# Moving the clearing of the Toeplitz tile ahead of the rotation tables, and three input shifts ahead of the last B transposes

### What is the reference?

```python
dt = jnp.exp(log_dt)[:, None]
lr = jnp.exp(a_re * dt) * jnp.cos(a_im * dt)
li = jnp.exp(a_re * dt) * jnp.sin(a_im * dt)
...
bur = jnp.einsum('blgc,gpc->lbgp', u, bbr)      # bui likewise; x0 enters at step 0
_, _, xr, xi = lax.associative_scan(s5_combine, (ar, ai, bur, bui), axis=0)
y = einsum('lbgp,gcp->blgc', xr, c_re) - einsum('lbgp,gcp->blgc', xi, c_im)
y = y.reshape(bt, l, D_MODEL) + d * n
```

### What was edited?

The memset of `toep` and its wait for `c_copied` move in GpSimd's queue from the middle of the table loop to a place ahead of the wait for the last MLP products and of all table work; GpSimd's own wait for the memset goes. On TensorE the first three `shifted` move ahead of `b_turned(12)`.

```diff
             pool.wait_ge(s5_zero, 3)
+            pool.wait_ge(c_copied, 20)
+            pool.memset(arena[:, to0:to0 + SB * 128], 0.0).then_inc(toep_zero, 1)
+
             for i in range(8):
                 pool.wait_ge(main_ready, g.of[("down", 0, i, 3)][2])
...
             while n < JP:
-                if n == 8:
-                    pool.wait_ge(c_copied, 20)
-                    pool.memset(arena[:, to0:to0 + SB * 128], 0.0).then_inc(toep_zero, 1)
-                    pool.wait_ge(toep_zero, 1)
...
+            for i in range(3):
+                shifted(i)
             b_turned(12)
             keep_busy(bank(("BT", 13))[:, 0:T], 3)
             b_turned(13)
-            for i in range(3):
-                shifted(i)
             sumsq_part(3, 7)
```

### Where does the old version spend its time?

How to read it: one execution, slowest core, us unless ns; L and a number is a source line. 1 busy time by engine, 2 the same in 40 slices (tenths; PEclk the granted TensorE clock), 3 DMA queues, 4 the chain that set the end, 5 groups by cost and what they waited for, 6 DMA issues and landing times.

```text
span 984.6 us, 17683 instructions
## 1 busy us (share of the span) xinstructions
PE 945.4 (96%) x6795; PEld 869.4 (88%) x6795; DVE 632.5 (64%) x1140; ACT 474.1 (48%) x834; POOL 133.3 (14%) x220
## 2 busy tenths in 40 slices
PE   6999999989988999999999989999999999999997
PEld 6998478777886689999999967799999999999997
DVE  5653897788885379956674654795766666443453
ACT  6433465664453347744343455235666655433353
POOL 3420141000123300000002289000000000000000
PEclk9999999999999899999999999967999999999999
DMA  8580032321347725444444400500444444433431
GB/s 323 195 316 19 26 91 87 108 75 39 100 145 228 272 89 212 171 161 156 161 166 172 171 1 2 225 1 1 153 172 166 157 156 166 166 156 155 152 142 49
DMA packets 34485, 135.42 MB, mean 138 GB/s; under 512 B 5273, under 2 KB 17433, under 8 KB 21858
## 3 DMA queue, kind: packets, MB, share of 16 engines
q1 hardware_dynamic: 28370, 117.37, 33.1%
q0 software_dynamic: 6032, 16.92, 5.0%
HBM read 130.11 MB, written 4.17 MB: 136 GB/s over the span
## 4 chain that ended last, share of the span: by engine, by line
PE 79%; DVE 10%; issue 4%; POOL 3%; ACT 2%; DMA 1%; POOLq 1%; SPq 0%; DVEq 0%; ACTq 0%
PE ps L903 19%; PE ps L905 18%; PE ps L904 18%; PE ps L935 5%; POOL arena L802 2%; PE ps L1451 1%; PE ps L1108 1%; PE ps L1110 1%; PE ps L1109 1%; PE ps L1459 1%; PE ps L1468 1%; POOLq L726 1%; PE ps L1467 1%; PE ps L1031 1%; PE ps L1429 1%
## 5 line engine op out<-in xcount | busy, mean ns | idle before, releaser
L905 PE MATMUL ps<-a2hi_split,ring_split 128*128 128x288 f32 x512 | 150.5, 294 | 0.0
L905 PEld LDWEIGHTS ps<-a2hi_split,ring_split 128*128 128x128 f32 x512 | 96.4, 188 | 0.0
L903 PE MATMUL ps<-nhi_split,hi_split 128*128 128x288 f32 x320 | 95.1, 297 | 0.1
L905 PE MATMUL ps<-nhi_split,ring_split 128*128 128x288 f32 x320 | 94.1, 294 | 0.0
L1993 DVE TENSOR_TENSOR ring_split<-ring,hi_split 128x2048 fp32r<-128x2048 f32 x36 | 82.2, 2285 | 17.4 <-ACT hi_split L1563 17.4
L1563 ACT ACTIVATE hi_split<-ring 128x2048 fp32r<-128x2048 f32 x36 | 68.7, 1910 | 31.2 <-PE ps L905 22.7
L1108 PE MATMUL ps<-sq_split,hT_split 128*128 128x288 f32 (+1 forms) x256 | 78.0, 305 | 5.7 <-DVE pages_lo_split L2165 3.3
L903 PE MATMUL ps<-up_nhi_split,up_hi_split 128*128 128x288 f32 x256 | 76.2, 298 | 0.1
L903 PE MATMUL ps<-a2hi_split,hi_split 128*128 128x288 f32 x256 | 75.8, 296 | 0.0
L904 PE MATMUL ps<-up_lo_split,up_hi_split 128*128 128x288 f32 x256 | 75.5, 295 | 0.0
L904 PE MATMUL ps<-up_lo_split,hi_split 128*128 128x288 f32 x256 | 75.5, 295 | 0.0
(11 more groups left out here) (430 smaller groups left out, 2609.9 us busy)
## 6 DMA issues: line engine op xcount, KB each, us to landing
ring<-in_stream SPq DMA_DIRECT2D x96, 1024.0 KB, 4.9
arena<-in_ckvT SPq DMA_DIRECT2D x64, 128.0 KB, 2.1
arena<-in_ckv POOLq DMA_DIRECT2D x26, 128.0 KB, 3.0
ring<-in_ckv POOLq DMA_DIRECT2D x21, 128.0 KB, 2.4
arena<-in_wu POOLq DMA_DIRECT2D x1, 2240.0 KB, 10.1
arena<-in_ckv SPq DMA_DIRECT2D x17, 128.0 KB, 2.9
arena<-in_s POOLq DMA_DIRECT2D x4, 512.0 KB, 4.8
out_gla_s<-arena POOLq DMA_DIRECT2D x4, 512.0 KB, 3.4
```

Source lines behind the costliest of these rows:

```text
L903: pe.matmul(ps[:, 0:T], wh[:, k, col:col + P], xh, start=first and k == which[0], stop=False)
L905: mm = pe.matmul(ps[:, 0:T], wl[:, k, col:col + P], xh, start=False, stop=last and k == which[-1])
```

### What were the times without the change?

| | before |
|---|---|
| median of 3 runs | 974.06 us (973.59 to 986.61) |
| profiled execution, its own time | 986.61 us |
| its span | 984.6 us |
| PE busy | 945.4 us (96%) |
| DVE busy | 632.5 us (64%) |
| ACT busy | 474.1 us (48%) |
| POOL busy | 133.3 us (14%) |
| chain that ended last | PE 79%, DVE 10%, issue 4%, POOL 3% |

### What did the forecast say?

TensorE was taken to set the pace through the gate stage, then VectorE's chain, which needs GpSimd's tables. 974.06 + 7 to 9 (delay) + 12.5 (fallen clock) = 993.5 to 995.5; predicted 994 us, range 979 to 1002.

### Did it help?

The edit cost 3.0% of the run time.

| | before | after |
|---|---|---|
| median | 973.83 us (4 runs, 973.02 to 986.61) | 1001.08 us (4 runs, 1000.61 to 1004.0) |
| profiled execution, its own time (span) | 986.61 us (984.6) | 1000.3 us (998.3) |
| ratio, 95% interval | | 1.0297 [1.0269, 1.0323] |

The kernel became slower by 3%. The profiled execution of before holds a fall of TensorE's clock in mid-stage that most of its executions do not have (986.61 us, at a mean granted clock of 0.974, against about 973.5 us), so differences between the two profiles are smaller than those between the medians.

The account below looks back on a forecast made before the run.

Parts of the forecast that it names:

- VectorE's 2.13 us wait for the cleared tile goes: Before the gate stage: VectorE no longer waits for the clearing of `toep`, which can bring that stage forward by 2.13 us.
- The tables come late, since GpSimd runs in order: GpSimd's rotation tables, 52.0 us of work, start at 581.4 and end at 633.4; VectorE waits 6.6 us longer.
- The load of the initial states holds the first sums back, so that they begin 9.2 us late: State stage: load issued at 633.4 instead of 616.91, landing 5.8 us later; first sums at about 639.7 rather than 630.45.
- The delay costs 7 to 9 us, TensorE idling 8 to 10 us ahead of the stage: Right before the state stage's sparse products TensorE idles some 8 to 10 us; the sum takes 7 to 9 us.
- Moving the three shifts changes nothing that ends last: On TensorE: placing the three shifts ahead of the B transposes changes nothing that ends last; no cost was given.
- The clock falls behind the gap and costs 12.5 us: State stage: after TensorE's idling its clock falls, more likely than not in most executions, adding 12.5 us; without it about 982.
- the sum of 19.5 to 21.5 us: Whole kernel: 7 to 9 us of delay and 12.5 us for the fallen clock, added to 974.06 us.

### Why was the prediction wrong on sizes and right on the cause?

**Main cause.** The change put GpSimd's whole table chain behind the clearing of the Toeplitz tile, the tables came late, TensorE idled 5.02 us ahead of the S5 state stage, and its granted clock then stood at 0.50 from that gap until behind the three throw-away products that the kernel issues late in that stage to keep TensorE busy, some 63 us later. From its first product to the first GLU product the state stage took 73.8 us (626.85 to 700.62), against 47.35 us in a run with the memset in its old place, the shifts moved and the clock full: 26.4 us of the 27.25 us between the medians (1001.08 and 973.83). Making only the tables late in the kernel before, with nothing moved, measured 1006.09 us; keeping TensorE busy with 11 throw-away products in the changed kernel brought it back to 980.58 us, with 24 of them to 983.25 us. The low clock also changed what sets the pace of the stage. At full clock, with 24 products in the gap, VectorE was busy for 45.73 and TensorE for 45.33 of 48.00 us, and in the run with only the shifts moved, also at full clock, the chain that ended last went mainly through VectorE; at half clock, in the changed kernel, TensorE was busy for 61.00 of 61.00 us and VectorE for 39.84, and the chain went through TensorE alone.

The Trainium skill ("TensorE: Matmul & The Clock Gate", Part 1) says that "the default state is throttled, and activity releases the throttle", and its section on HAM oscillation that pauses of TensorE lead back to the low clock. The trace agrees on the pause: 1.00 ahead of the gap of 5.02 us, 0.50 behind it. On the release it agrees only in part: with TensorE counted busy for 61.00 of 61.00 us the clock stayed at 0.50, and it was 0.98 at 690 to 694 us, behind the three keep-busy products of 288 columns.

The prediction, point by point (994 us, range 979 to 1002; measured 1001.08):

- *VectorE's 2.13 us wait for the cleared tile goes.* It held: its first copy into the tile followed at once on the work before it, at 580.19 us. TensorE's wait behind it, 2.13 us ahead of the lag products of gate 3, went too.
- *The tables come late, since GpSimd runs in order.* It held. Their lateness was over-sized: a chain of 52.0 us was forecast, from its length before; it took 626.39 - 578.57 = 47.8 us, and VectorE waited 5.55 us for it instead of the forecast 6.6. Started at another time it met less VectorE work (see the last section).
- *The load of the initial states holds the first sums back, so that they begin 9.2 us late.* It failed. The 5.8 us to landing was the lower of two loads' figures, and belonged to the later load of `p`; that of the initial states took 7.2 us before, when it was issued among the weights' transfers (DMA share 0.77 to 1.02). In the changed kernel it was issued while the DMA engines were nearly idle (share 0.09) and landed in 2.9 us, and ScalarE began 3.35 us after its issue without a wait that the trace puts down to it. The first sums began at 631.73 us against 630.45 before, which is 4.2 us later counted from the first product of the gates, and behind the second inputs at half clock.
- *The delay costs 7 to 9 us, TensorE idling 8 to 10 us ahead of the stage.* It failed, through the two points above: TensorE idled 5.02 us. Counted from TensorE's first product of the gates of layer 0, the state stage begins after 626.85 - 558.09 = 68.8 us, against 627.32 - 561.01 = 66.3 before: 2.5 us later. Without its gap of 5.02 us the stage would have begun 2.6 us earlier than before: TensorE no longer stands 2.13 us ahead of the lag products of gate 3, and these no longer run slowed behind that wait (1.95 instead of 3.15 us). The profile of before also holds a short low clock at 574 to 580 us (0.72) that the one of after lacks, so the 2.5 us are those of two executions and not a clean price.
- *Moving the three shifts changes nothing that ends last.* It failed in a small way: moved alone they cost 975.59 - 972.23 = 3.4 us by the medians, ratio 1.0031 [1.0013, 1.0049], with a wait of 1.93 us for a bank that VectorE had yet to empty. In the changed kernel this wait lies ahead of the one for the tables; with the shifts put back the changed kernel measured 1002.88 us, no faster.
- *The clock falls behind the gap and costs 12.5 us.* The mechanism was right, and the clock fell in every execution of the changed kernel (mean granted clock 0.959 to 0.961); this is the term of the sum that failed by size. The 12.5 us came from an execution of before whose clock fell 19 us into the stage and was low for about 31 us. Behind a gap at the start of the stage it was low for about 63 us, and cost 26.4. The price of a microsecond at low clock is the same in both, an estimate of 12.5 / 31 = 0.40 and 26.4 / 63 = 0.42 us; what the forecast missed is how long the clock stays down when it is down from the first product of the stage.

So the sum of 19.5 to 21.5 us was made of a delay forecast at three times its size and a clock term at less than half, and the measured 27.25 us came out as near to it as it did by luck: the two errors have opposite signs. By the ratio of the runs, 1.0297 of 973.83 us is 1002.8, just above the range.

What stays open is the last few microseconds. With the gap filled by 11 products the kernel is still 1.0107 [1.0052, 1.0161] of before, 7.8 us by the medians. Its profile has the stage beginning 632.32 - 561.61 = 70.7 us after the gates' first product, 4.4 us later than before; about 2 of these are the fill's end behind VectorE's first inputs, and TensorE's wait for the moved shifts, 3.10 us there, lies in the same stretch. The remaining 3.4 us are not traced to a cause; executions differ by more than that ahead of this stretch (the gates' first product came at 558.09 to 563.77 us in profiles of the changed kernel and its two filled forms, the same code for TensorE up to there). Why the clock fell in mid-stage in the profiled execution of before, without such a gap, was not tried either. Two of the 25 executions of before took about 986 us, both at a mean granted clock of 0.974, and the slowest of the four runs with 11 products (989.6 us, 0.976 against 0.988 to 0.991 in the others) looks like one more such fall.

### What carries over to other kernels?

When an instruction with a wait is moved forward in an in-order queue, everything behind it takes over that wait: trace what the last instruction of that queue releases, and how much slack it had (here 9.9 us before the change, from the end of the last table instruction at 616.67 + 0.16 = 616.83 us to VectorE's first inputs at 626.74, all of it used up). A short idle of TensorE is to be priced by the stretch behind it and not by its own length. Here 5 us of waiting cost 26 us, because the stage of narrow products that follows did not bring the clock back; the wait of 2.13 us that TensorE had before the change, ahead of the lag products, slowed these by 1.2 us (3.15 against 1.95), and the clock was 1.00 again at 595 to 598 us. If the length of a low-clock stretch is read from a trace, ask where it began and what ended it before it is used as a price.

### What did the runs show of the hardware?

In the changed kernel the state stage kept the clock low while TensorE was counted as busy throughout: 61.00 of 61.00 us at 0.50. With the gap ahead of it filled by 24 products the same stage ran at 1.00 with TensorE busy for 45.33 of 48 us. In the traced executions the clock that the stage had at its first products is the one it kept up to the keep-busy products; only the profiled execution of before changed it midway.

GpSimd's table work ran slower with VectorE's work next to it. The chain that ended last, before, and after (start, us, what), shows the same two squarings of 32 columns:

```profile
569.29 0.64 POOL arena L802
570.00 0.66 POOL arena L802
```

```profile
585.15 0.25 POOL arena L805
585.47 0.25 POOL arena L805
```

Before, VectorE was then in the middle of five products of two tiles in SBUF, some 0.7 us each:

```profile
568.41 3.58 DVE L2452 TENSOR_TENSOR arena<-arena 128x512 f32<-128x512 f32 x5
```

Each of GpSimd's small products lasted about as long as one of VectorE's (0.64 to 0.66 instead of 0.25 us), and the chain of after, started behind that work, was 4 us shorter (47.8 against 52.0). No run changed VectorE's work alone. The Trainium skill ("SBUF — State Buffer", Who interferes with whom) says that a VectorE instruction with two SBUF inputs contends with a GpSimd instruction that reads SBUF; the trace agrees, with 0.64 to 0.66 us beside VectorE's products and 0.25 us without them.
